# A gated feed-forward stage: the first feature pair by plain products instead of Strassen products

**Profiler page.** One profiled execution on the slowest core, in us unless ns is written; L12 is line 12 of the kernel. 1 busy time (PEld: TensorE's weight loads), 2 busy tenths in 40 slices (PEclk: granted clock), 3 DMA queues, 4 the chain that ended last, 5 costly groups with the idle time before them and its releaser, 6 DMA issues. The chain is left out here.

```text
span 1046.8 us, 12077 instructions; the slowest of 8 cores (1037.9 to 1046.8 us)
## 1 busy us (share of the span) xinstructions
PE 982.5 (94%) x4479; PEld 798.9 (76%) x4479; DVE 694.5 (66%) x872; ACT 453.1 (43%) x683; POOL 420.4 (40%) x218
## 2 busy tenths in 40 slices
PE   3769999999999999999999999999999999899886
PEld 2557888888888888887788888888778888667665
DVE  3887977677678667747777657762788524555453
ACT  6553533342342432423333433641346433485654
POOL 3476886366356456504455214300100005015454
PEclk9899999999999999999999999999999999999999
DMA  8003342223223224079974335002225106999990
GB/s 241 1 1 121 111 151 108 96 99 113 100 91 127 85 91 151 28 230 309 322 221 130 94 108 171 1 1 101 86 81 152 31 1 110 271 300 324 299 313 22
DMA packets 100636, 141.03 MB, mean 135 GB/s; under 512 B 20481, under 2 KB 68802, under 8 KB 99170
## 3 DMA queue, kind: packets, MB, share of 16 engines
q1 hardware_dynamic: 91362, 122.79, 37.5%
q10 hardware_dynamic: 9024, 17.30, 5.5%
q0 software_dynamic: 192, 0.16, 0.1%
HBM read 119.43 MB, written 20.81 MB: 134 GB/s over the span
## 5 line engine op out<-in xcount | busy, mean ns | idle before, releaser
L89 PE MATMUL bank<-b_hi,a_w_hi 128*128 128x512 f32 x616 | 242.6, 394 | 20.3 <-DVE b_lo L521 13.7
L90 PE MATMUL bank<-b_lo,a_w_hi 128*128 128x512 f32 x616 | 241.3, 392 | 0.0
L91 PE MATMUL bank<-b_hi,a_w_lo 128*128 128x512 f32 x616 | 241.2, 391 | 0.0
L89 PEld LDWEIGHTS bank<-b_hi,a_w_hi 128*128 128x128 f32 x616 | 116.6, 189 | 48.7 <-issue 14.0
L91 PEld LDWEIGHTS bank<-b_hi,a_w_lo 128*128 128x128 f32 x616 | 116.6, 189 | 24.6
L90 PEld LDWEIGHTS bank<-b_lo,a_w_hi 128*128 128x128 f32 x616 | 116.7, 189 | 23.9
L89 PE MATMUL bank<-down_hi,act_hi 128*128 128x512 f32 x308 | 120.3, 391 | 2.5 <-DVE down_lo L810 2.1
L339 POOL TENSOR_TENSOR a_w_sum<-raw_up 128x512 f32<-128x512 f32 x55 | 78.8, 1438 | 104.6 <-PE bank L91 70.9
L91 PE MATMUL bank<-down_hi,act_lo 128*128 128x512 f32 x308 | 119.9, 389 | 0.0
L90 PE MATMUL bank<-down_lo,act_hi 128*128 128x512 f32 x308 | 119.9, 389 | 0.0
L281 DVE TENSOR_TENSOR a_w_lo<-a_w_sum,a_w_hi 128x512 fp32r<-128x512 f32 x110 | 115.5, 1054 | 5.5 <-ACT a_w_hi L274 5.5
(11 more groups left out here) (282 smaller groups left out, 1806.1 us busy)
## 6 DMA issues: line engine op xcount, KB each, us to landing
raw_act<-act_scratch ACTq DMA_DIRECT2D x30, 512.0 KB, 5.9
act_scratch<-act_sums SPq DMA_DIRECT2D x11, 1280.0 KB, 5.0
proj_raw<-w_in SPq DMA_DIRECT2D x48, 256.0 KB, 4.6
raw_gate<-w_gate SPq DMA_DIRECT2D x11, 1024.0 KB, 5.4
raw_up<-w_up SPq DMA_DIRECT2D x11, 1024.0 KB, 5.4
f_raw<-w_gate SPq DMA_DIRECT2D x11, 1024.0 KB, 13.3
f_raw<-w_up SPq DMA_DIRECT2D x11, 1024.0 KB, 16.3
f_down<-w_down SPq DMA_DIRECT2D x11, 1024.0 KB, 13.0
```

Source lines behind the costliest of these rows:

```text
L89: pe.matmul(out, w_hi, r_hi, start=first, stop=False)
L90: pe.matmul(out, w_hi, r_lo, start=False, stop=False)
L91: return pe.matmul(out, w_lo, r_hi, start=False, stop=last)
```

**Starting point.**

- time, median of 3 runs: 1051.19 us
- time of the profiled execution: 1048.59 us
- its span on the slowest core (core 1): 1046.8 us
- spans of the 8 cores: 1037.9 to 1046.8 us
- TensorE busy: 982.5 us (94%)
- TensorE busy, 0 to 50 us / 50 to 80 us / 80 to 100 us: 25.6 / 21.6 / 18.2 us
- TensorE busy, 100 to 400 us: 300.0 us
- granted TensorE clock at 30 to 40 us / 70 to 80 us: 0.75 / 0.83
- waits of TensorE for `b_lo` in the first 130 us: 13.7 us, 4 times
- GpSimd busy, 50 to 70 us: 19.9 us

**Reference program.**

```python
def rmsnorm(x, g):
    xf = x.astype(jnp.float32)
    y = xf * lax.rsqrt(jnp.mean(xf * xf, axis=-1, keepdims=True) + EPS)
    return (y * g.astype(jnp.float32)).astype(x.dtype)

def swiglu(x, w_gate, w_up, w_down):
    return (jax.nn.silu(x @ w_gate) * (x @ w_up)) @ w_down
...
        x = x + 0.5 * swiglu(rmsnorm(x, norm_ffn1[l]), w1_gate[l], w1_up[l], w1_down[l])
        h = rmsnorm(x, norm_mix[l])
```

**Modification.** The first pair (`s` 0 and 1) no longer goes by the seven products. It is computed plainly, over all 8 blocks of the contraction, for the first half of the tokens (gate, then up) and then for the second half (gate, then up); SiLU is taken and multiplied for each half straight from the banks. Its weights are split whole into `direct_hi` and `direct_lo`. The seven operands of the activations are made meanwhile, and are first needed by the second pair (`FIRST = 2`). The loads come in another order: gate in two pieces, the second half's `x`, up, and then the second pair's weights as soon as the raw buffers are split.

```diff
+FIRST = 2
+SEQUENCE = [(s, n) for s in range(FIRST, MATS) for n in range(NPROD)]
...
+SUM_ORDER = (1, 3, 5, 6, 4)
+PLACE_OF = {A11: 0, A21: 3, A12: 4, A22: 2}
...
+    b_sum[4] = mem.at("b_sum_early", 207, [P, QK, BANK])
...
+    d_hi = [mem.at(f"direct_hi{m}", w_at[m] + 6, [P, KD, 2 * P], F32R) for m in range(2)]
+    d_lo = [mem.at(f"direct_lo{m}", w_at[m] + 20, [P, KD, 2 * P], F32R) for m in range(2)]
...
+    def wait_free(eng, s, n):
+        if s >= FIRST + 2:
+            eng.wait_ge(product_done, PLACE[s - 2, n] + 1)
+        elif n >= 3:
+            eng.wait_ge(direct_done, 3 + s % 2)
...
     def sync(sp):
...
-        load_weights(sp, 0)
+        for part, done in zip(range(2), (piece_loaded, raw_loaded[0])):
+            ks = slice(part * QK, (part + 1) * QK)
+            sp.dma_start(raw[0][:, ks], views[0][:, ks, 0:2 * P]).then_inc(done, 16)
+        load_x(range(4, TT))
         load_weights(sp, 1)
-        load_x(range(4, TT))
+        for m in range(2):
+            sp.wait_ge(d_ready, 2 * (m + 1))
+            load_weights(sp, FIRST + m)
...
     def gpsimd(pool):
...
+        pool.wait_ge(h_ready, QK)
+        pool.wait_ge(floated, QK)
+        for ks in PIECES:
+            add_blocks(pool, 1, summed_by_pool, ks)
+        weight_sums(FIRST, A_SUMS[:2])
+        pool.wait_ge(floated, QK + KD)
         for ks in PIECES:
             add_blocks(pool, 4, summed_by_pool, ks)
+        pool.wait_ge(summed_by_pool, 2)
+        for ks in PIECES:
+            add_blocks(pool, 6, summed_by_pool, ks)
+        weight_sums(FIRST, A_SUMS[2:])
+        for s in range(FIRST + 1, MATS):
             weight_sums(s)
...
     def scalar(act):
...
+        def high_direct(m, part):
+            act.wait_ge(raw_loaded[m], 16) if m or part else act.wait_ge(piece_loaded, 16)
+            ks = slice(part * QK, (part + 1) * QK)
+            act.activation(d_hi[m][:, ks], raw[m][:, ks], ACT.Copy).then_inc(d_high, 1)
+        def high_tiles(half, kds):
+            for kd in kds:
+                hi, _, whole = operand(half, kd)
+                act.wait_ge(turned, position(half, kd))
+                act.activation(hi, turn_place(half, kd)[:], ACT.Copy, scale=gain[:, kd:kd + 1]).then_inc(h_high, 1)
+                if half or kd >= QK:
+                    act.activation(whole, turn_place(half, kd)[:], ACT.Copy, scale=gain[:, kd:kd + 1]).then_inc(floated, 1)
+        def silu_direct(half):
+            act.wait_ge(direct_done, 2 * half + 1)
+            for i in range(2):
+                act.activation(acc[0][:, i, half], banks[i][:], ACT.Silu).then_inc(direct_silu, 1)
...
         statistics(0)
+        statistics(1)
+        high_direct(0, 0)
         act.wait_ge(gain_loaded, 16)
+        high_tiles(0, range(QK))
+        high_direct(0, 1)
+        act.wait_ge(turned, KD)
+        high_tiles(0, range(QK, KD))
+        high_direct(1, 0)
+        high_direct(1, 1)
+        statistics(2)
+        statistics(3)
+        silu_direct(0)
+        for n in range(3):
+            high_weights(act, FIRST, n)
+        high_tiles(1, range(QK, KD))
+        high_pieces(1, (summed_by_pool, 1), (summed_by_pool, 2))
+        act.wait_ge(turned, 2 * KD)
+        high_tiles(1, range(QK))
+        act.wait_ge(direct_done, 2)
+        high_pieces(3, (summed_by_vector, 1), (summed_by_vector, 2))
+        act.wait_ge(summed_by_pool, 6)
+        high_pieces(5, (summed_by_vector, 3), (summed_by_vector, 4))
+        high_pieces(6, (summed_by_pool, 5), (summed_by_pool, 6))
+        silu_direct(1)
+        for n in range(3, NPROD):
+            high_weights(act, FIRST, n)
+        act.wait_ge(direct_done, 4)
+        high_pieces(4, (summed_by_pool, 3), (summed_by_pool, 4))
+        for s, n in SEQUENCE:
...
     def vector(dve):
...
+        def float_and_low(half, kds):
+            for kd in kds:
+                hi, lo, whole = operand(half, kd)
+                dve.wait_ge(h_high, position(half, kd))
+                dve.tensor_scalar(whole, turn_place(half, kd)[:], gain[:, kd:kd + 1], None, ALU.mult).then_inc(float_by_vector, 1)
+                dve.wait_ge(float_by_vector, kd + 1)
+                dve.tensor_tensor(lo, whole, hi.bitcast(F32), ALU.subtract).then_inc(h_ready, 1)
...
+        def multiply_direct(half):
+            dve.wait_ge(direct_silu, 2 * half + 2)
+            dve.wait_ge(direct_done, 2 * half + 2)
+            for i in range(2):
+                last = dve.tensor_tensor(acc[1][:, i, half], banks[2 + i][:], acc[0][:, i, half], ALU.mult)
+                last.then_inc(direct_act if not (half and i) else act_ready, 1)
...
         statistics(0)
+        statistics(1)
+        low_direct(0, 0)
         dve.wait_ge(gain_loaded, 16)
+        float_and_low(0, range(QK))
+        low_direct(0, 1)
+        low_tiles(0, range(QK, KD))
+        low_direct(1, 0)
+        low_direct(1, 1)
+        statistics(2)
+        statistics(3)
+        for n in range(3):
+            low_weights(dve, FIRST, n)
+        low_tiles(1, range(QK, KD))
+        low_pieces(1)
+        multiply_direct(0)
+        low_tiles(1, range(QK))
+        dve.wait_ge(floated, QK + KD)
+        for ks in PIECES:
+            add_blocks(dve, 3, summed_by_vector, ks)
+        dve.wait_ge(summed_by_vector, 2)
+        for ks in PIECES:
+            add_blocks(dve, 5, summed_by_vector, ks)
+        for n in (3, 5, 6):
             low_pieces(n)
+        for n in range(3, NPROD):
+            low_weights(dve, FIRST, n)
+        multiply_direct(1)
+        low_pieces(4)
+        for s, n in SEQUENCE:
...
     def tensor(pe):
...
+        def direct(half, m, kd):
+            first, final = kd == ORDER[half][0], kd == ORDER[half][-1]
+            hi, lo, _ = operand(half, kd)
+            pe.wait_ge(d_ready, 2 * m + kd // QK + 1)
+            pe.wait_ge(h_ready, position(half, kd))
+            for i in range(2):
+                rows = slice(i * P, (i + 1) * P)
+                last = split_product(pe, banks[2 * m + i][:], d_hi[m][:, kd, rows], d_lo[m][:, kd, rows], hi, lo, first, final)
+            if final:
+                last.then_inc(direct_done, 1)
...
+        for j in range(4):
+            pe.wait_ge(scaled, j + 1)
+            for kd in range(6):
+                last = turn_tile(0, kd, j)
+                if j == 3:
+                    last.then_inc(turned, 1)
+        for kd in ORDER[0]:
+            direct(0, 0, kd)
+            if kd < 2:
+                turn(0, 6 + kd)
+        pe.wait_ge(floated, QK)
+        for i, kd in enumerate(ORDER[0]):
+            direct(0, 1, kd)
+            if i == 4:
+                pe.wait_ge(scaled, TT)
+                for early in ORDER[1][:QK]:
+                    turn(1, early)
+        for i, kd in enumerate(ORDER[1][QK:]):
+            pe.wait_ge(floated, QK + i + 1)
+            turn(1, kd)
+        pe.wait_ge(direct_silu, 2)
+        for kd in ORDER[1]:
+            direct(1, 0, kd)
+        pe.wait_ge(direct_act, 2)
+        for kd in ORDER[1]:
+            direct(1, 1, kd)
         for s, n in SEQUENCE:
             m, number = s % 2, PLACE[s, n]
...
+            if number == 0:
+                pe.wait_ge(direct_silu, 4)
+            if number == 2:
+                pe.wait_ge(act_ready, 1)
+            if s == FIRST and n in SUM_ORDER:
+                pe.wait_ge(b_ready, 2 * SUM_ORDER.index(n) + 2)
```

More of the change, by code:

```diff
@@ L159 @@
 MATS = 2 * PAIRS_F
-SEQUENCE = [(s, n) for n in range(NPROD) for s in range(2)] + [(s, n) for s in range(2, MATS) for n in range(NPROD)]
+FIRST = 2
+SEQUENCE = [(s, n) for s in range(FIRST, MATS) for n in range(NPROD)]
 PLACE = {sn: i for i, sn in enumerate(SEQUENCE)}
@@ L179 @@
 COPIED, ADDED, WHOLE = counted()
-EARLY = 4
-FIRST_NEXT = {4: (0, 1, 2, 3), 5: (4, 5), 6: (6,)}
 def turn_bank(half, kd):
@@ L193 @@
 STORES = 32
-DIRECT = {n: b[0] for n, (_, b, _) in enumerate(PRODUCTS) if b[1] is None}
+SUM_ORDER = (1, 3, 5, 6, 4)
+PLACE_OF = {A11: 0, A21: 3, A12: 4, A22: 2}
 def first_half(nc, mem, x_dram, norm_gain, w_gate, w_up, act_dram, ident, banks, down):
@@ L231, in first_half @@
     gain_loaded, squared, mean_ready, root_ready = (sem(s) for s in "gain_loaded squared mean_ready root_ready".split())
-    rstd_ready, turned = sem("rstd_ready"), sem("turned")
-    scaled_by_scalar, scaled_by_vector = sem("scaled_by_scalar"), sem("scaled_by_vector")
-    float_by_scalar, float_by_vector = sem("float_by_scalar"), sem("float_by_vector")
+    rstd_ready, turned, float_by_vector = sem("rstd_ready"), sem("turned"), sem("float_by_vector")
+    scaled, floated, h_high, h_ready = sem("scaled"), sem("floated"), sem("h_high"), sem("h_ready")
     summed_by_pool, summed_by_vector = sem("b_summed_by_pool"), sem("b_summed_by_vector")
     b_high, b_ready = sem("b_high"), sem("b_ready")
+    piece_loaded, d_high, d_ready = sem("piece_loaded"), sem("direct_high"), sem("direct_ready")
+    direct_done, direct_silu, direct_act = sem("direct_done"), sem("direct_silu"), sem("direct_act")
```

(191 more changed lines are left out.)

14 lines of the change are left out of this document (removed).

**Effect.** The kernel needs nearly the same time, 0.42% less.

The changed kernel takes 1047.12 us (median of 8 runs, the fastest 1045.2), the kernel before 1053.53 us in the same series (median of 8, the fastest 1050.17). The ratio is 0.9958 with a 95% interval of 0.9941 to 0.9975: 4.4 us faster (0.0042 x 1053.53), clear of the noise, but about a third of the 14 us that were forecast.

The account below looks back on a forecast made before the run. TensorE was taken to wait for operands in the first 90 us, the second pair's start setting the end. 71 us plus 1.5 and 2 gave an effective start of 75 against 89.7: 14 us, from 1051 to 1037 us, range 1029 to 1046.

Parts of the forecast that it names:

- What bounds the stage: First 90 us: TensorE waits for operands, then is busy throughout; moving the second pair's start moves the end as much.
- The plain products' own price: First pair's plain matmuls: 0.22 to 0.23 us each; the second half's 96 take 22 us.
- The 24 additional matmuls: First pair: 192 plain matmuls in place of 168, costing 5.5 us more.
- The way to the second half: First pair: first matmul near 17 us, gate done at 27, up 28 to 40, second half 43 to 65 us.
- The step that failed: Start of the second pair: 1.5 us of waiting for the multiplication, added to 71 us.
- The lowered clock: Second pair: 2 us lost at a lowered clock, added to its start.
- The sum: Second pair: 71 us plus 1.5 and 2 us, an effective start of 75 us against 89.7, 14 us won.
- The reference core: Kernel before: the second pair's first matmul starts at 89.72 us, the start against which the gain was reckoned.
- The way to a slower kernel: GpSimd starved by VectorE, queues chaining on it: second pair past 111 us, 1073 us; slower by over 2%: chance 0.02.

**Why the prediction was right in its mechanism and wrong in its size.**

The main cause of the small gain: the changed kernel does start the second feature pair 16 us earlier (73.74 us against 89.72 us on core 1), but two products later TensorE stands still for 9.41 us, and the lowered clock behind that takes 2.3 us more. The third product of that pair waits until VectorE has multiplied the first pair's second half, and VectorE is late because it works off ten other operations first, at about twice their own time, beside GpSimd's sums. This was shown by taking it away: with the multiplication moved ahead and GpSimd's next sums held until VectorE was done, the wait was gone and the kernel took 0.9888 of the time before (0.9864 to 0.9912), against 0.9958 (0.9941 to 0.9975) for the change alone.

- **What bounds the stage.** The forecast said that TensorE waits for operands in the first 90 us, and that the start of the second pair moves the end. This was right: on core 1 the fourth product of that pair comes 4.1 us earlier (98.02 to 93.91 us), and so does the first matmul of the next stage, the down projection.
- **The plain products' own price.** Forecast were 22 us for a half of the tokens; measured were 22.0 us for the second half (49.74 to 71.8 us). Right. The 24 additional matmuls cost what was said and were not the trouble.
- **The way to the second half.** Forecast were a first matmul at 17 us, gate done at 27 us, and the second half from 43 to 65 us; it was 19.13, 32.5 and 49.74 to 71.8 us, nearly 7 us late. Part of that is the slowing named above: VectorE's two low parts of the up weights took 6.42 us beside GpSimd's first sums, where one took 1.22 us before them, and up's first matmul came at 33.28 us. The second pair waits, as forecast, for ScalarE's SiLU behind GpSimd's sums of activations. Its start was put at 71 us and was 73.74 us, and that this is only 2.7 us off is partly luck: the four sums, forecast from 50 us on with 22.39/5 us each (17.9 us), began at 55.63 us, 5.6 us late, but took 13.0 us, 4.9 us less.
- **The step that failed.** The forecast charged "1.5 us of waiting for the multiplication". It measured 9.41 us on core 1 and 7.8 to 9.4 us over the eight cores. The forecast shows no working for its 1.5 us, but that is near what VectorE's list gives if GpSimd rests: six low parts of 1.17 us and four of 0.63 us are 9.5 us in place of the 17.9 us measured, which leaves about 1 us of the 9.41 (an estimate). What was missing is GpSimd's part: a low part of 128x1024 took 2.24 us beside its weight sums. With GpSimd's sums for the up weights held and VectorE's order unchanged, the ten operations took 12.5 us and the wait fell by 5.4 us, from 9.4 to 4.0 us or from 7.8 to 2.4 us according to the core's clock. With the order changed alone, the multiplication ahead of all but two of the ten, this wait was gone, but two others of 1.1 and 2.3 us (core 1) came behind it, and the kernel took 0.9918 of the time before.
- **The lowered clock.** Forecast were 2 us. The twelve matmuls after the wait took 5.03 us in place of 2.73 us, which is 2.3 us on core 1 (1.5 to 2.5 us over the cores). Right. On the four cores where the clock had fallen before, after the 2.0 us wait ahead of the pair, that cost some 1.5 us besides.
- **The sum.** 71 + 1.5 + 2 is 74.5 us, taken as an effective start of 75 us; with the measured terms it is 73.74 + 9.41 + 2.3 = 85.4 us. Against 89.7 us that is the 4 us which were measured. With both edits the second pair starts at 73.03 us with no wait behind it and 1.7 us at the lowered clock, an effective start of 74.7 us: on core 1 the forecast describes that kernel, not the one that was built, though its time is 11.8 us under the kernel before and not 14.
- **The reference core.** The 89.7 us came from the slowest core of the profiled execution, one of the late ones at this point: its first matmul of the down projection was at 471.2 us, the mean of the eight at 469.2 us. So even without the wait the mean won 12.3 us, not 15.1 us as core 1.
- **The way to a slower kernel** that the forecast named was GpSimd starved by VectorE, with all that is chained behind it, and so a late start of the second pair. What acted is akin to it but runs the other way: GpSimd drew out VectorE's list, behind the start of the pair. It took back most of the gain, not all of it.

GpSimd and VectorE slow each other here in a way that the Trainium skill describes: "SBUF — State Buffer", section "Summary: rules for kernel authors", says that where a VectorE instruction has two SBUF inputs (SBUF is the memory in which the kernel keeps its operands) while a GpSimd instruction reads SBUF, the second one to issue waits until the first has finished. The changed kernel's trace agrees for the sums, which have both inputs in SBUF: VectorE's four 128x1024 sums took 13.44 us from 56.19 us while GpSimd's four took 6.25 + 6.73 us, 3.1 to 3.4 us each on both engines, as when the two take turns. The kernel before shows a stretch without turns (last section).

What stays open: the load order (the second half's `x` ahead of the up weights) was not run by itself. In the changed kernel's trace, from 20 us to the start of the second pair, no wait of TensorE, ScalarE or VectorE on core 1 names a load. The 2.0 us wait for the SiLU is left in every kernel after the change, and none tried to take it away. The two edits gain 9.7 us over the changed kernel at the first matmul of the down projection (466.6 to 456.9 us, mean of the cores), and the ratios give 7.4 us; whether the 2.3 us between them are lost in a later stage is not settled, for they are within the uncertainty of the ratios.

**What to carry to other kernels.**

When work is moved ahead, read each engine's list at the place where the new order puts it, and price every operation with what the other engines do at that moment. For a VectorE operation with both inputs in SBUF, a duration taken from a stretch where GpSimd rested is not the duration beside it: here it doubled (1.17 to 2.24 us). The multiplication, which reads one input from TensorE's result buffers, took 1.27 us for two either way. Such a short operation that frees a resource for the engine that bounds the kernel (here two result buffers) belongs ahead of operand preparation that is needed only later, and the sums for a later matrix can wait until the engine that is behind has caught up.

**What the runs showed of the hardware that was not expected.**

- The two engines share unequally from case to case. In the changed kernel VectorE's and GpSimd's 128x1024 sums took turns, at 3.1 to 3.4 us each. In the kernel before one such sum of GpSimd, begun at 50.09 us, took 10.1 us, while VectorE ran operations back to back from 50.89 to 57.9 us in their undisturbed times (two 128x1024 sums in 2.35 us, where two beside GpSimd took 6.7 us in the changed kernel). Which of the two happens was not isolated.
- The same wait of 1.9 to 2.0 us ahead of the second pair, right behind the second half's dense products, was followed by a fall of the clock on some cores and not on others. In the four traces after the change and after the edits, the pair's first twelve matmuls took 4.2 to 4.4 us on 24 of 32 cores (0.43 us apart at first, the lower level) and 2.8 us on 8; on core 1 the granted clock between 70 and 80 us was 0.83 in all three experiments and 1.00 in the changed kernel. Each of the four traces has cores of both sorts, so the edit alone does not decide it; what does was not isolated.
